# A reordered start of a fused hybrid decoder block: attention of the first slab directly behind its queries

## The edit

The steps before the loop over slabs are listed anew. Weight loads become steps of their own (LW), split and reordered: kv first, then q in halves, z, the fold weights, pz, then the gate weights one per tile of slab 1 and the rest after the fold. Slab 0's attention (`att`) follows its queries and is interleaved with slab 1's input work (`slab1`); the fold (FA, FB) and the history (HP) come behind it; then slab 0's pooling branch (`pool`) is interleaved with slab 1's queries and the first two gate products. The loads of slab 1's x tiles stand before slab 0's values in the list. The tiles pu, sz and spz are doubled, the halo gets a transposed tile of its own, in mT, and the space for transfer descriptors is set to 8192. The constants are loaded from ScalarE's queue, which also runs one exponential on zeros ahead of them.

```diff
+    def att(s):
+        pl.give(pl.two("S", s, 0, 0))
+        pl.give(pl.two("S", s, 0, 1))
+        chunk("Z", s, 0)
+        yield
+        for t in range(NT):
+            pv = pl.two("PV", s, t, 0)
+            if t < 3:
+                pl.give(pl.two("S", s, t + 1, 0))
+            yield
+            pl.add("PV1", s, t)
+            pl.add("FD", s, t)
+            pl.give(pv)
+            if t < 3:
+                pl.give(pl.two("S", s, t + 1, 1))
+                chunk("Z", s, t + 1)
+            yield
+            if t > 0:
+                chunk("FT", s, t - 1)
+            yield
+        chunk("FT", s, 3)
+        yield
+
+    def pool(s):
+        chunk("PU", s, 0)
+        yield
+        for g in range(4):
+            if g < 3:
+                chunk("PU", s, g + 1)
+            yield
+            pl.add("PF", s, g)
+            pz(s, g)
+            yield
...
     for t in range(NT):
         pl.add("LX", 0, t)
+    pl.add("LT", 0)
     pl.add("LX", HALO, 0)
-    pl.add("LT", 0)
+    pl.add("LW", "kv")
+    head = (0, 0), (0, 1), (0, 2), (0, 3), (HALO, 0)
+    loads = {0: ("q0",), 1: (), 2: ("q1",), 3: ("z0", "z1"), 4: ("puT", "pz")}
+    for n, tile in enumerate(head):
+        pl.add("SQ", *tile)
+        pl.add("CP", *tile)
+        for name in loads[n]:
+            pl.add("LW", name)
+        if n > 0:
+            chunk("TR", *head[n - 1])
+    for t in range(NT):
+        pl.add("LX", 1, t)
     for t in range(2):
...
+        chunk("V", 0, t)
     pl.one("QK", 0, 4)
+    for t in range(2, NT):
+        chunk("V", 0, t)
     chunk("TR", HALO, 0)
...
+    def slab1():
+        yield
+        for t in range(NT):
+            pl.add("SQ", 1, t)
+            pl.add("CP", 1, t)
+            pl.add("LW", "g", t)
+            if t == 1:
+                pl.add("LW", "b0")
+            if t > 1:
+                chunk("V", 1, t - 2)
+            yield
+            if t > 0:
+                chunk("TR", 1, t - 1)
+            yield
+            yield
+        chunk("V", 1, 2)
+        yield
+        chunk("TR", 1, 3)
+        yield
+
+    drive([att(0), slab1()])
+    pl.one("QK", 1, 4)
+    chunk("V", 1, 3)
     for kc in range(8):
         chunk("FA" if kc % 2 == 0 else "FB", 0, kc)
         if kc == 3:
-            qa(0, 3)
+            qa(1, 4)
+    for oc in (4, 5):
+        pl.add("LW", "g", oc)
+    pl.add("LW", "b1")
+    for oc in (6, 7):
+        pl.add("LW", "g", oc)
+    pl.add("LW", "out")
     for g in range(4):
         chunk("HP", HALO, g)
-    next(g1)
-    chunk("PU", 0, 0)
-    next(g1)
-    pl.add("PF", 0, 0)
-    drive([b(0), chain(g1, a2(1))])
...
+    drive([pool(0), qk(1), gates()])
     chunk("PU", 1, 0)
     pl.add("PF", 1, 0)
...
-    nc = bass.Bass("TRN2", target_bir_lowering=False)
+    nc = bass.Bass("TRN2", target_bir_lowering=False, dynamic_dma_scratch_size=8192)
...
-        pu = sb("pu", [128, 16 + W], F32)
+        pu = [sb(f"pu{i}", [128, 16 + W], F32) for i in range(2)]
...
-                        if nth[st] > 1:
-                            e.wait_ge(sem("dve_go"), nth[st] - 1)
-                        e.activation(out=sz[:, :], in_=bank(bankof[st]), func=AF.Tanh, scale=0.5).then_inc(sem("act_sz"), 1)
+                        if nth[st] > 2:
+                            e.wait_ge(sem("dve_go"), nth[st] - 2)
+                        e.activation(out=sz[nth[st] % 2][:, :], in_=bank(bankof[st]), func=AF.Tanh, scale=0.5).then_inc(sem("act_sz"), 1)
```

More of the change, by code:

```diff
@@ L224, in make_plan @@
         pl.add("LX", 0, t)
+    pl.add("LT", 0)
     pl.add("LX", HALO, 0)
-    pl.add("LT", 0)
-    for t in range(2):
[L228 to L238, removed]
+    pl.add("LW", "kv")
[10 more added lines that the diff above has]
+        pl.add("LX", 1, t)
+    for t in range(2):
+        chunk("V", 0, t)
     pl.one("QK", 0, 4)
+    for t in range(2, NT):
+        chunk("V", 0, t)
     chunk("TR", HALO, 0)
-    chunk("V", 0, 3)
-    next(g1)
+    pl.one("QK", 0, 0)
+    qa(0, 4)
     pl.one("QK", HALO, 4)
-    qa(0, 4)
+    qa(0, 0)
     chunk("V", HALO, 0)
-    pl.one("QK", 0, 0)
+    pl.one("QK", 0, 1)
     qa(HALO, 4)
-    for c in range(1, 4):
+    for c in range(2, 4):
         pl.one("QK", 0, c)
         qa(0, c - 1)
+    qa(0, 3)
+    pl.add("LT", 1)
+    def slab1():
[20 more added lines that the diff above has]
+    chunk("V", 1, 3)
     for kc in range(8):
@@ L253, in make_plan, with qk, gates @@
         if kc == 3:
-            qa(0, 3)
+            qa(1, 4)
[5 more added lines that the diff above has]
+    pl.add("LW", "out")
     for g in range(4):
         chunk("HP", HALO, g)
-    next(g1)
-    chunk("PU", 0, 0)
-    next(g1)
-    pl.add("PF", 0, 0)
-    drive([b(0), chain(g1, a2(1))])
+    def qk(s):
+        for c in range(4):
+            pl.one("QK", s, c)
+            if c > 0:
+                qa(s, c - 1)
+            yield
+        qa(s, 3)
+        yield
+    m0 = m(0)
+    def gates():
+        for _ in range(6):
+            yield
+        next(m0)
+        yield
+        next(m0)
+        yield
+    drive([pool(0), qk(1), gates()])
     chunk("PU", 1, 0)
@@ L266, in make_plan @@
             ga = a1(s + 2)
-            drive([b(s + 1), m(s)], ga)
+            drive([b(s + 1), m0 if s == 0 else m(s)], ga)
             drive([chain(ga, a2(s + 2)), o(s)])
@@ L314, in build_program @@
         w_pu = sb("w_pu", [128, 8, 512], BF16)
-        w_q = sb("w_q", [128, 8, 512], BF16)
+        w_q = sb("w_q", [128, 4, 8, 128], BF16)
         w_z = sb("w_z", [128, 8, 512], BF16)
@@ L338, in build_program @@
         vA = sb("vA", [128, 9, 2, 65], BF16)
-        sz = sb("sz", [128, 512], F32)
+        sz = [sb(f"sz{i}", [128, 512], F32) for i in range(2)]
         PT = [sb(f"PT{i}", [128, 2, 4, 128], BF16) for i in range(2)]
@@ L348, in build_program @@
         pooled = sb("pooled", [128, W], F32)
-        spz = sb("spz", [128, W], F32)
+        spz = [sb(f"spz{i}", [128, W], F32) for i in range(2)]
         gpT = [sb(f"gpT{i}", [128, 4, W], BF16) for i in range(2)]
@@ L353, in build_program @@
         mT = sb("mT", [128, 8, W], BF16)
+        hTh = mT[:, 4:6, :].rearrange("p a b -> p (a b)").rearrange("p (k t) -> p k t", k=8)
         mstage = gpT[1][:, 0:2, :].rearrange("p a b -> p (a b)").bitcast(F32)[:, 0:384]
@@ L381, in build_program, with h_of @@
             xprev[st] = xorder[n - NX] if n >= NX else None
+        cp_no, cps = {}, {True: 0, False: 0}
+        for st in pl.steps:
+            if st[0] == "CP":
+                cps[st[1] <= 0] += 1
+                cp_no[st] = cps[st[1] <= 0]
+        def h_of(s):
+            return hTh if s == HALO else hT[s % 2]
         def tile_no(s, t):
@@ L389, in xs_wait @@
         def xs_wait(e, s, t):
[L390 to L393, removed]
+            e.wait_ge(sem("dve_xs" if s <= 0 else "act_xs"), cp_no[("CP", s, t)])
         def kslot(s, t):
@@ L482, in _ @@
                         rstd(stat[st], "act_ss", nth[st])
[L483 to L487, removed]
+                    elif k == "LW":
+                        if s == "kv":
+                            wload(w_kv.rearrange("p a b -> p (a b)"), w_in_d[:, IN_KV:IN_KV + 2048], "kv")
+                        elif s in ("q0", "q1"):
+                            c = 2 * int(s[1])
+                            wload(w_q[:, c:c + 2, :, :].rearrange("p a b c -> p (a b c)"),
+                                  w_in_d[:, IN_Q + 1024 * c:IN_Q + 1024 * (c + 2)], s)
+                        elif s in ("z0", "z1"):
+                            c = 4 * int(s[1])
+                            wload(w_z[:, c:c + 4, :].rearrange("p a b -> p (a b)"),
+                                  w_in_d[:, IN_Z + 512 * c:IN_Z + 512 * (c + 4)], s)
+                        elif s == "puT":
@@ L488, in _ @@
                             wload(pw, pw_d[:, :, :], "pw")
                             wload(puT, puT_d[:, :, :], "puT")
[L490 to L502, removed]
+                        elif s == "pz":
+                            wload(w_pz.rearrange("p a b -> p (a b)"), w_in_d[:, IN_PZ:IN_PZ + 4096], "pz")
+                        elif s in ("b0", "b1"):
+                            c = 4 * int(s[1])
+                            wload(w_bp[:, c:c + 4, :, :].rearrange("p a b c -> p (a b c)"),
+                                  w_bp_d[:, c:c + 4, :, :].rearrange("p a b c -> p (a b c)"), "bp%d" % (c // 4))
+                            wload(w_ba[:, c:c + 4, :, :].rearrange("p a b c -> p (a b c)"),
+                                  w_ba_d[:, c:c + 4, :, :].rearrange("p a b c -> p (a b c)"), "ba%d" % (c // 4))
+                        elif s == "g":
+                            oc = st[2]
+                            wload(w_g[:, oc, :, :, :].rearrange("p a b c -> p (a b c)"),
+                                  w_in_d[:, IN_G + 2048 * oc:IN_G + 2048 * (oc + 1)], f"g{oc}")
+                        elif s == "out":
+                            e.wait_ge(sem("pe_fa"), 4)
```

(70 more changed lines are left out.)

7 lines of the change are left out of this document (1 added, 6 removed).

## What the kernel has to compute

```python
h = rms_norm(x, norm_gain[l])
proj = h @ w_in[l]                       # D_MODEL -> IN_COLS columns
pool_u, pool_z, q, k, v, attn_z, gate_logits = jnp.split(proj, SPLIT_POINTS, axis=-1)
pooled = causal_multiscale_pool(pool_u)  # trailing means over 2, 4, 8, 16 rows, minus the row
pooled = jnp.einsum('bsgc,gcd->bsgd', pooled, pool_w[l]).reshape(B, S, POOL_WIDTH) * pool_scale[l]
pool_branch = (pooled * jax.nn.silu(pool_z)) @ w_branch_pool[l]
q, k = apply_rope(q, cos, sin), apply_rope(k, cos, sin)
o = sliding_window_gqa_with_sinks(q, k, v, attn_sinks[l])   # window 128, 8 query heads, 2 key heads
attn_branch = (o * jax.nn.silu(attn_z)) @ w_branch_attn[l]
gates = jax.nn.sigmoid(gate_logits).reshape(B, S, N_BRANCHES, D_MODEL)
merged = gates[:, :, 0] * pool_branch + gates[:, :, 1] * attn_branch
x = x + merged @ w_out[l]
return rms_norm(x, final_gain)
```

## Baseline

| | before |
|---|---|
| time, median of 3 runs | 481.69 us (480.45 to 481.76) |
| profiled execution | 482.77 us, span of the slowest core 481.2 us |
| TensorE busy | 408.3 us (85%) |
| VectorE, ScalarE, GpSimd busy | 242.8, 186.4, 161.7 us |
| chain that ended last | PE 66%, DVE 10%, issue 9%, ACT 6%, DMA 4%, POOL 4% |
| one exponential of scores on ScalarE (128x1024) | 1021 ns |
| one mask product on VectorE (128x1024) | 832 ns |

### Profiler output for the unedited kernel

One profiled execution on the slowest core, in us unless ns is written; L12 is line 12 of the kernel. 1 busy time (PEld: TensorE's weight loads), 2 busy tenths in 40 slices (PEclk: granted clock), 3 DMA queues, 4 the chain that ended last, 5 costly groups with the idle time before them and its releaser, 6 DMA issues.

```text
span 481.2 us, 7247 instructions; the slowest of 8 cores (476.5 to 481.2 us)
## 1 busy us (share of the span) xinstructions
PE 408.3 (85%) x2296; PEld 199.0 (41%) x2296; DVE 242.8 (50%) x349; ACT 186.4 (39%) x303; POOL 161.7 (34%) x213
## 2 busy tenths in 40 slices
PE   0177588974999999897999998997999988999893
PEld 0143454432444444443444444443444443444341
DVE  1343556674366663456575744475454545623235
ACT  4134454532447332453475424434243323321111
POOL 3345344423135612235225423233414251222301
PEclk9998699987899999998999999998999999999987
DMA  7999999992004000112603001116000001340004
GB/s 224 234 219 165 158 232 237 159 166 49 0 1 167 9 2 0 46 71 95 228 3 130 1 2 41 49 45 250 13 2 1 0 1 44 138 170 0 1 0 175
DMA packets 15909, 42.45 MB, mean 88 GB/s; under 512 B 1408, under 2 KB 2048, under 8 KB 15872
## 3 DMA queue, kind: packets, MB, share of 16 engines
q0 software_dynamic: 6800, 13.24, 17.8%
q1 hardware_dynamic: 9072, 28.75, 17.2%
HBM read 46.84 MB, written 8.39 MB: 115 GB/s over the span
## 4 chain that ended last, share of the span: by engine, by line
PE 66%; DVE 10%; issue 9%; ACT 6%; DMA 4%; POOL 4%; DVEq 1%; ACTq 0%; POOLq 0%; SPq 0%
PE ps L570 37%; PE ps L698 8%; PE ps L684 5%; PE ps L673 5%; PE ps L582 4%; DMA sb_w_kv<-w_in_l 3%; PE ps L633 2%; DVE sb_xb L958 2%; ACT sb_ts L750 2%; DVE sb_sz L937 2%; DVE sb_qg L857 1%; ACT sb_ts L749 1%; PE ps L649 1%; PE ps L595 1%; POOL sb_st_rs L472 1%
## 5 line engine op out<-in xcount | busy, mean ns | idle before, releaser
L570 PE MATMUL ps<-sb_hT,sb_w_g 128*128 128x512 bf16 x512 | 118.6, 380 | 0.0
L543 POOL TENSOR_TENSOR sb_mT<-sb_sg 128x512 bf16<-128x512 f32 x32 | 42.3, 1323 | 141.0 <-DVE sb_sg L951 141.0
L570 PEld LDWEIGHTS ps<-sb_hT,sb_w_g 128*128 128x128 bf16 x512 | 49.7, 98 | 58.6 <-issue 2.1
L698 PE MATMUL ps<-sb_w_out,sb_mT 128*128 128x512 bf16 x256 | 60.4, 387 | 6.8 <-POOL sb_mT L543 4.1
L787 ACT ACTIVATE sb_sg<-ps 128x512 f32<-128x512 f32 x32 | 19.1, 596 | 74.9 <-POOL sb_mT L543 65.3
L947 DVE SCALAR_TENSOR_TENSOR sb_sg<-sb_sg,ps 128x512 f32<-128x512 f32 x32 | 21.9, 683 | 49.2 <-PE ps L673 49.2
L921 DVE TENSOR_TENSOR sb_PT<-sb_PT,sb_msk 128x1024 bf16<-128x1024 bf16 x32 | 26.6, 832 | 29.9 <-ACT sb_PT L773 29.7
L698 PEld LDWEIGHTS ps<-sb_w_out,sb_mT 128*128 128x128 bf16 x256 | 24.8, 99 | 35.8 <-issue 9.8
L570 PE MATMUL ps<-sb_hT,sb_w_pz 128*128 128x512 bf16 x128 | 34.3, 417 | 5.6 <-DVE sb_qg L857 5.4
L800 ACT ACTIVATE sb_sg<-sb_xb 128x1024 bf16<-128x1024 f32 x16 | 16.9, 1057 | 54.6 <-DVE sb_xb L958 54.6
L469 POOL TENSOR_SCALAR sb_st_rs<-sb_st_ss 128x1 f32<-128x1 f32 x33 | 6.8, 206 | 92.7 <-ACT sb_sg L800 63.7
(11 more groups left out here) (83 smaller groups left out, 554.1 us busy)
## 6 DMA issues: line engine op xcount, KB each, us to landing
sb_xb<-x_c SPq DMA_DIRECT2D x32, 512.0 KB, 6.7
out_c<-sb_xb SPq DMA_DIRECT2D x16, 512.0 KB, 2.9
sb_w_g<-w_in_l POOLq DMA_DIRECT2D x8, 512.0 KB, 37.4
sb_w_out<-w_out_l POOLq DMA_DIRECT2D x1, 2048.0 KB, 45.2
sb_cs<-cosT SPq DMA_DIRECT2D x4, 256.0 KB, 6.3
sb_sn<-sinT SPq DMA_DIRECT2D x4, 256.0 KB, 7.7
sb_w_q<-w_in_l POOLq DMA_DIRECT2D x1, 1024.0 KB, 21.9
sb_w_out<-w_puT_l POOLq DMA_DIRECT2D x1, 1024.0 KB, 24.8
```

What stands on the lines that cost most here:

```text
L543: e.tensor_tensor(out=mT[:, st[2], :], in0=sg0[:, :], in1=sg1[:, :], op=ALU.add).then_inc(sem("pool_m"), 1)
L570: mm = e.matmul(bank(bankof[st], n), lhsT=wt[:, kc, :], rhs=hT[s % 2][:, kc, 0:n], start=(kc == 0), stop=(kc == 7))
L698: mm = e.matmul(bank(y + half), lhsT=mT[:, kc, t * 128:(t + 1) * 128], rhs=w_out[:, kc, half * 512:(half + 1) * 512], start=(kc == 0), sto ...
```

## On the chip

Change in run time: +2.5%.

| | before | changed |
|---|---|---|
| median | 481.73 us (4 runs, 480.45 to 481.89) | 492.98 us (4 runs, 492.81 to 494.49) |
| ratio, 95% interval | | 1.0246 (1.0220 to 1.0273) |
| profiled execution | 482.77 us, span 481.2 us | 494.49 us, span 493.0 us |
| TensorE busy | 408.3 us | 412.7 us |

The kernel became 11.3 us slower.

What follows compares the result with a forecast made beforehand. It took TensorE in the first 122 us as bound by waits through VectorE, GpSimd and first weights. Slab 1's attention 16 us earlier plus 3.5 us of gate products, less 2 us: 481.7 - 17.5 gives 464 us, range 454 to 477.

Steps and rivals of the forecast that it cites:

- Weights of keys and values 5 us earlier: At the start: w_kv issued before the first norm factor, constants no longer queued behind an x tile, estimated 5 us earlier.
- Attention from about 44 us: Slab 0's attention, no longer sharing its tiles with the pooling branch, runs from about 44 to 72 us.
- From there 62 us to slab 1's Z product: Stretch from about 44 us through attention, fold, history and pool phase to slab 1's attention near 106 us.
- Its first term: Slab 0's attention: 7 us per tile, 28 us in all, to about 72 us, slab 1's transposes between.
- Its second term: Folded weights moved behind attention: fold and history take about 10 us, to 82 us.
- Its third term: Pool phase set by GpSimd: ten additions at about 1.33 us, four rotary products, copies and hand-overs, about 24 us.
- the 106 us predicted for slab 1's Z product: Slab 1's attention, begun at 121.92 us before, starts near 106 us, 16 us earlier, two gate products done already.
- The 2 us taken back: Deducted from the 19.5 us gross gain for colliding weights and x tiles and later pairs of work less well filled.
- The rival given for the slow side: TensorE at half clock from 44 to beyond 100 us, gate weights late: loss about 4, 486 us; slower 0.06.

## Looking back

### Why the prediction was wrong

The prediction was 464 us (454 to 477) and a faster kernel; it became slower, 493 us.

The main cause of the measured outcome: the change loads the halo's x tile behind five cosine, sine and mask tables. It then lands at 27.3 us instead of about 13, ScalarE and VectorE work their lists in order and stand in front of it (13.67 us on ScalarE), and behind it in VectorE's list stands the last transposed tile of slab 0, whose transposes TensorE had finished at about 17.4 us. So the first key product comes at 31.90 us (28.82 before the change), though its weights were there at 19.6. With those two lines exchanged and nothing else, the kernel took 484.0 us instead of 493.0: this is some 9 of the 11.3 us. Holding slab 1's x tiles back until 41 us changed nothing (ratio 1.0269 against 1.0246, intervals overlapping); holding back four weight transfers brought the halo's tile in at 22.0 us, so the weights account for about 5 us of its lateness and its place in the queue for the rest.

This alone does not explain the miss: with the tile early the kernel takes 484.0 us, still not faster than before (ratio 1.0050) and 20 us above the forecast. The second cause is a longer middle, the stretch from slab 0's last rotated query to slab 1's first Z product. Without the 3.5 us of the two gate products it took 77.9 us, against 65.8 before the change. The spans of the two profiled kernels differ by 11.8 us, and the parts are: the start 2.3 us shorter, the middle 12.1 us longer, everything behind it 2.0 us longer. With the halo's tile first they are 11.5 us shorter, 11.0 us longer and 2.0 us longer, which makes 1.5 us. So the new order won a head start of 11.5 us, of which the late tile took 9, and the longer middle costs 11 to 12 us in either kernel.

Why the middle is longer is shown only in part. Before the change the fold's matmuls, some 3.9 us of TensorE from 48.70 to 56.8 us, filled its waits for rotated queries; in the changed kernel TensorE stands still there for 5.09 us, and the fold comes later on top. TensorE was busy 62.6 us in the middle at a granted clock of 0.81, against 50.7 us at 0.86; by an estimate from these rows (busy time times clock), at 0.86 the same work would have taken 3.6 us less. Its idle time in the middle grew from 15.1 to 18.8 us. None of these three was changed alone.

Point by point:

- Weights of keys and values 5 us earlier: right in direction. Their first product starts at 19.61 us, against 22.78 before, 3.2 us. The transfer was issued only 1.4 us earlier, at 7.48 us, because GpSimd stood in front of it for the constants, and these came later, not earlier: they landed at 5.3 us before the change and at 6.9 us from ScalarE's queue. GpSimd's row of the changed kernel (start us, us, what, [idle before <- what ended it]):

```profile
7.48 0.92 POOL L551 DMA_DIRECT2D sb_w_kv<-w_in_l  x1 [5.35 <-DMA sb_cst<-cst]
```

- Attention from about 44 us: this is the first step that failed. It took for granted that nothing but w_kv held the start, and passed over the exchange of two load lines in the diff. Measured 54.07 us, 10 us late; with the lines exchanged back, 44.84 us, so the rest of this step was right.
- From there 62 us to slab 1's Z product: this is the second step that failed, in all three of its terms, and it took 81.1 us with the late tile and 80.1 us with the early one.
- Its first term, attention in 28 us, then slab 1's keys: mis-sized. From first scores to slab 1's keys it took 37.5 us (54.07 to 91.60). ScalarE holds the exponentials behind slab 1's sum of squares, GpSimd's factor and the scaling. Taking the sums one tile ahead brought slab 1's keys to 87.88 us and the kernel to 490.6 us, so this is 3.7 of the 9.5 us. The granted clock belongs to it: after its idle time TensorE took 3.62 us for a Z product that takes 1.89 us at the full clock.
- Its second term, fold and history in 10 us: with slab 1's keys 13.1 us (91.60 to 104.68); the key product at the low clock alone is 3.57 us.
- Its third term, the pool phase as GpSimd's 24 us: mis-sized, because the sum left out TensorE's own products. It took 30.5 us (104.68 to 135.19). TensorE has 15 products of eight matmuls there, at about 1.73 us each some 26 us, and 4.3 us of waits for rotated queries. GpSimd was busy 17.1 us. The chain of waits runs over TensorE for the first 12 us of the phase and then over GpSimd's rotary products and additions and over VectorE, so that naming GpSimd was right for the second part only (start us, length us, what):

```profile
101.53 15.41 PE ps L668 x88
118.27 1.27 POOL sb_ts L608
124.12 1.07 POOL sb_pA L625
138.07 1.04 DVE sb_gpT L1011
```

- These misses add up: 10.1 + 9.5 + 3.1 + 6.5 = 29.2 us, which is the distance from the 106 us predicted for slab 1's Z product to the 135.2 measured.
- The 2 us taken back, for transfers that collide and for later work less well filled: the second part alone measured 2.0 us, from slab 1's Z product to the end. In the first 40 us behind that product TensorE waits 3.4 us for VectorE, and before the change 0.2 us. The collision of the weights with the halo's tile came on top.
- The rival given for the slow side was half clock and gate weights arriving late. No wait for gate weights shows up to 150 us. The lower clock came (0.66 from 80 to 100 us), but the 9 us of the late tile are not its work: it stayed in the kernel with the halo's tile first (0.76 and 0.73 from 60 to 100 us), which runs in 484.0 us. In the longer middle it has the share estimated above.

Open is whether separating attention from pooling costs time by itself. Sharing the tiles again, with the late halo tile in place, took 489.1 us, but together with the early halo tile 486.2 us, because TensorE then stood 13.31 us for the fold weights, loaded late in the new order.

### What to carry to other kernels

When a diff reorders the first loads, write down for every early transfer who waits for it, and what stands behind that waiter in its in-order list: a tile that the first products don't need can hold the whole start. Sum TensorE's own products for each stage before naming another engine as its limit. Work that filled another stage's waits is not free to move: measure what the stage costs without it. When stages change places, their weights must change places too, and a gain measured alone may vanish when the start moves.

### What the runs showed of the hardware

From issue to landing the same 512 KB load took 9.2 us ahead of the tables before the change, 10.7 us with it put back in front (12.0 us with shared tiles as well), 15.1 us behind them with four weight transfers held (one run), and 19.9 to 21.4 us behind them with the weights beside it. So its time under load was set by its place in its own queue and by what ran on another queue, more than by its size. Taking away 2 MB issued later on the same queue did not shorten it (20.6 us). The constants, 43.5 KB, took 3.8 us from SyncE's queue behind one x tile, and 5.8 us from ScalarE's queue, issued 0.4 us earlier.
